# Who forms the three weight sums of a pair of feed-forward chunks: VectorE or GpSimd

## The edit

The three sums of each pair leave DVE's program and are written into GpSimd's, t1 ahead of the issue of the adding DMA, t2 and t4 behind it. The operands, the waits and the signals are the same; 12 pairs in three feed-forwards give 36 instructions. The list `DVE_SUMS` is renamed `PAIR_SUMS`.

```diff
             def weight_sums(f):
+                n0 = U_FFN[f]
+
+                def low_done(p, i):
+                    pool.wait_ge(low_ready, n0 + FFN_AT["P", p, i] + 1)
+
                 for p in PAIRS:
+                    pool.wait_ge(x11_in, 32 * pair_seq(f, p) + 32)
+                    pool.wait_ge(x12_in, 32 * pair_seq(f, p) + 32)
+                    if p > FIRST_PAIR:
+                        low_done(pair_before(p), 7)
+                    nc.gpsimd.tensor_tensor(t1_block(p), b12_block(p), X11, ALU.subtract).then_inc(t_ready, 1)
                     pool.wait_ge(t_ready, sums_made(f, p, 1))
                     block = b12_block(p).rearrange("p (k c) -> p k c", k=4)
                     for j in range(2):
                         src = FFN_W[f][j][4 * P:D, (p + 1) * FC:(p + 2) * FC]
                         pool.dma_start(block[:, :, j * FC:(j + 1) * FC], src.rearrange("(k p) c -> p k c", p=P), accum_op=ALU.add
                                        ).then_inc(t3_in, 16)
+                    pool.wait_ge(x22_in, 32 * pair_seq(f, p) + 32)
+                    if p > FIRST_PAIR:
+                        low_done(pair_before(p), 4)
+                    else:
+                        pool.wait_ge(sums_low, f + 1)
+                    nc.gpsimd.tensor_tensor(XT2, X22, t1_block(p), ALU.add).then_inc(t_ready, 1)
+                    pool.wait_ge(x21_in, 32 * pair_seq(f, p) + 32)
+                    low_done(p, 6)
+                    nc.gpsimd.tensor_tensor(XT2, X21, XT2, ALU.subtract).then_inc(t_ready, 1)
...
-                def t1(p):
-                    dve.wait_ge(x11_in, 32 * pair_seq(f, p) + 32)
-                    dve.wait_ge(x12_in, 32 * pair_seq(f, p) + 32)
-                    if p > FIRST_PAIR:
-                        low_done(pair_before(p), 7)
-                    nc.vector.tensor_tensor(t1_block(p), b12_block(p), X11, ALU.subtract).then_inc(t_ready, 1)
-
-                def t2(p):
...
-                    nc.vector.tensor_tensor(XT2, X22, t1_block(p), ALU.add).then_inc(t_ready, 1)
-
-                def t4(p):
...
-                    nc.vector.tensor_tensor(XT2, X21, XT2, ALU.subtract).then_inc(t_ready, 1)
...
                 gated(0, 1)
                 gated(0, 0)
-                t1(2)
                 down(0)
                 hiddenT(0)
                 sums_lows()
                 gated(1, 0)
-                t2(2)
                 low_of(2, 1)
                 gated(1, 1)
                 low_of(2, 5)
                 low_of(2, 6)
-                t4(2)
                 low_of(2, 2)
```

More of the change, by code:

```diff
@@ L69 @@
 PLAIN = (0, 1, 6)
-DVE_SUMS = (1, 2, 4)
+PAIR_SUMS = (1, 2, 4)
 def next_pair(p):
@@ L550, in sums_made @@
         def sums_made(f, p, i):
-            return len(DVE_SUMS) * pair_seq(f, p) + DVE_SUMS.index(i) + 1
+            return len(PAIR_SUMS) * pair_seq(f, p) + PAIR_SUMS.index(i) + 1
         def p2_unit(j):
@@ L1562, in pair_product_done @@
                     dve.wait_ge(unit_used, n0 + FFN_AT["P", p, i] + 1)
-                def low_done(p, i):
-                    dve.wait_ge(low_ready, n0 + FFN_AT["P", p, i] + 1)
-                def t1(p):
-                    dve.wait_ge(x11_in, 32 * pair_seq(f, p) + 32)
-                    dve.wait_ge(x12_in, 32 * pair_seq(f, p) + 32)
-                    if p > FIRST_PAIR:
-                        low_done(pair_before(p), 7)
-                    nc.vector.tensor_tensor(t1_block(p), b12_block(p), X11, ALU.subtract).then_inc(t_ready, 1)
-                def t2(p):
[L1576 to L1581, removed]
-                    nc.vector.tensor_tensor(XT2, X22, t1_block(p), ALU.add).then_inc(t_ready, 1)
-                def t4(p):
-                    dve.wait_ge(x21_in, 32 * pair_seq(f, p) + 32)
-                    low_done(p, 6)
-                    nc.vector.tensor_tensor(XT2, X21, XT2, ALU.subtract).then_inc(t_ready, 1)
                 def x_sums():
@@ L1669, in ffn @@
                 low_of(4, 1)
-                t1(4)
                 hiddenT(3)
                 down(3)
-                t2(4)
                 gate_of(2, f_C21, 4)
@@ L1678, in ffn @@
                 low_of(4, 6)
-                t4(4)
                 low_of(4, 2)
@@ L1687, in ffn @@
                 up(6, 1)
-                t1(7)
                 gate_of(4, f_C12, 2)
@@ L1694, in ffn @@
                 low_of(7, 1)
-                t2(7)
                 gated(6, 1)
@@ L1703, in ffn @@
                 low_of(7, 6)
-                t4(7)
                 low_of(7, 2)
@@ L1717, in ffn @@
                 gate_of(7, f_C22, 3)
-                t1(9)
                 down(8)
                 hiddenT(8)
-                t2(9)
                 low_of(9, 5)
@@ L1724, in ffn @@
                 low_of(9, 6)
-                t4(9)
                 low_of(9, 2)
```

## The computation

```python
def swiglu(h, w1, w3, w2):
    return (jax.nn.silu(h @ w1) * (h @ w3)) @ w2
# x = x + swiglu(rms_norm(x, g), w1, w3, w2), three times in all
```

## Baseline

| | before |
|---|---|
| median of 2 runs | 951.82 us |
| span of the profiled execution | 949.9 us |
| chain of work that ended last | PE 99% |
| PE busy | 942.9 us (99%) |
| DVE busy | 795.1 us (84%) |
| ScalarE busy | 578.5 us (61%) |
| GpSimd busy | 80.7 us (8%) |
| granted TensorE clock, all 40 slices | 0.9 or more of full speed |

### Profiler output for the unedited kernel

How to read it: one execution, slowest core, us unless ns; L and a number is a source line. 1 busy time by engine, 2 the same in 40 slices (tenths; PEclk the granted TensorE clock), 3 DMA queues, 4 the chain that set the end, 5 groups by cost and what they waited for, 6 DMA issues and landing times.

```text
span 949.9 us, 12049 instructions
## 1 busy us (share of the span) xinstructions
PE 942.9 (99%) x4719; PEld 786.6 (83%) x4719; DVE 795.1 (84%) x827; ACT 578.5 (61%) x611; POOL 80.7 (8%) x87
## 2 busy tenths in 40 slices
PE   8999999999999999999999999999999999999998
PEld 7878888888899888888888888888888888888887
DVE  5988999989866877999989887965885779999996
ACT  6566676576663655676666666565744456665672
POOL 3511101101000000101101021001010001101010
PEclk9999999999999999999999999999999999999999
DMA  8746888785464436879786365457255485987751
GB/s 303 263 134 210 245 305 226 203 284 133 153 223 136 155 112 220 244 252 258 199 280 163 116 219 182 171 182 218 93 198 196 164 275 139 318 236 208 256 133 45
DMA packets 125849, 191.14 MB, mean 201 GB/s; under 512 B 7256, under 2 KB 87520, under 8 KB 125792
## 3 DMA queue, kind: packets, MB, share of 16 engines
q1 hardware_dynamic: 110992, 172.59, 53.9%
q0 software_dynamic: 14496, 17.57, 10.5%
q10 hardware_dynamic: 304, 0.20, 0.1%
HBM read 189.29 MB, written 1.05 MB: 200 GB/s over the span
## 4 chain that ended last, share of the span: by engine, by line
PE 99%; DMA 0%; ACT 0%; issue 0%; DVE 0%; ACTq 0%
PE psum L2149 27%; PE psum L2150 26%; PE psum L2154 26%; PE psum L2293 4%; PE psum L2142 2%; PE psum L2144 2%; PE psum L2143 2%; PE psum L2684 1%; PE psum L2695 1%; PE psum L2685 1%; PE psum L2310 1%; PE psum L2718 1%; PE psum L2334 1%; PE psum L2746 1%; PE psum L2493 0%; DMA gains<-in_norm_mix_g 0%
## 5 line engine op out<-in xcount | busy, mean ns | idle before, releaser
L1399 DVE TENSOR_TENSOR low<-raw,high 128x2048 fp32r<-128x2048 f32 (+1 forms) x109 | 245.3, 2252 | 60.1 <-ACT high L849 60.1
L849 ACT ACTIVATE high<-raw 128x2048 fp32r<-128x2048 f32 (+1 forms) x112 | 211.6, 1890 | 83.8 <-PE psum L2154 69.1
L2149 PE MATMUL psum<-high,xh 128*128 128x512 f32 x596 | 237.1, 398 | 0.0
L2150 PE MATMUL psum<-high,xl 128*128 128x512 f32 x596 | 232.6, 390 | 0.0
L854 ACT ACTIVATE high<-arena 128x2048 fp32r<-128x2048 f32 x88 | 168.7, 1917 | 76.3 <-PE psum L2154 72.1
L1405 DVE TENSOR_TENSOR low<-arena,high 128x2048 fp32r<-128x2048 f32 x88 | 200.5, 2284 | 11.1 <-ACT high L854 11.1
L2154 PE MATMUL psum<-low,xh 128*128 128x512 f32 x596 | 155.4, 390 | 0.0
L2149 PEld LDWEIGHTS psum<-high,xh 128*128 128x128 f32 x596 | 112.0, 188 | 23.3 <-issue 0.7
L2154 PEld LDWEIGHTS psum<-low,xh 128*128 128x128 f32 x596 | 111.7, 188 | 23.6 <-issue 0.3
L2150 PEld LDWEIGHTS psum<-high,xl 128*128 128x128 f32 x596 | 112.0, 188 | 22.0
L2149 PE MATMUL psum<-high,mh 128*128 128x512 f32 x256 | 102.1, 399 | 0.0
(11 more groups left out here) (252 smaller groups left out, 1183.8 us busy)
## 6 DMA issues: line engine op xcount, KB each, us to landing
raw<-in_ffn_w SPq DMA_DIRECT2D x68, 512.0 KB, 6.5
arena<-in_ffn_w SPq DMA_DIRECT2D x64, 512.0 KB, 7.5
raw<-in_w_in SPq DMA_DIRECT2D x50, 512.0 KB, 4.6
raw<-in_od_w_qkv SPq DMA_DIRECT2D x24, 512.0 KB, 4.6
raw<-in_w_ffn_down SPq DMA_DIRECT2D x22, 512.0 KB, 6.4
arena<-in_ffn_w POOLq DMA_DIRECT2D x16, 512.0 KB, 7.5
arena<-in_w_ffn_gate SPq DMA_DIRECT2D x16, 512.0 KB, 6.5
arena<-in_w_ffn_up SPq DMA_DIRECT2D x16, 512.0 KB, 8.2
```

The lines of the kernel that those rows point to most:

```text
L849: nc.scalar.activation(high[:, n % RING, 0:cols], raw[:, r, 0:cols], ACT.Copy).then_inc(high_ready, 1)
L1399: nc.vector.tensor_tensor(low[:, n % RING, 0:cols], raw[:, RING_AT[n] % RING, 0:cols], high[:, n % RING, 0:cols].bitcast(F32), ALU.subtrac ...
L2149: nc.tensor.matmul(out, sh, wh, start=start, stop=False, skip_group_check=True)
L2150: nc.tensor.matmul(out, sl, wh, start=False, stop=False, skip_group_check=True)
```

## Forecast, written ahead of the run

TensorE was taken to set the pace, with 99% of the chain of waits; DVE's 82 us gain near 0, so 951.8 us less perhaps 0.2 us of hand-overs gives 951.6 us, between 950.3 and 955.0.

## Timing with the edit

Run time went up by 6.7%.

The changed kernel takes 1015.14 us (two runs, 1014.21 and 1016.07) against 951.82 us: a ratio of 1.0665, 95% interval 1.0634 to 1.0696, so 63 us slower. The forecast was 951.6 us.

A forecast was written before the change was run, and what follows sets the result against it.

The forecast's parts named there:

- PE sets the pace, and DVE's 82 us are off the path: In the first feed-forward's stretches TensorE is always busy; 36 sums of 2.29 us leave DVE, direct gain near 0.
- A sum on GpSimd was priced at 4.60 us: Each of the 36 moved sums takes 4.60 us on GpSimd, 166 us in all, on an engine busy 81 of 950 us.
- The 4.60 us were measured beside a busy DVE whose small operations kept their length: Ground for giving only 5% to DVE and GpSimd two-input operations slowing each other where they overlap.
- such meetings: Overlapping two-input operations of DVE and GpSimd slow each other: sums about 9.2 us, some 7 us lost per feed-forward, 973 us; chance 5%.
- The lateness of the sums: Sums end later on GpSimd; tightest in the first pair, where t2 has 3.6 us left before ScalarE reads it, t4 4.7.

## Review

### Why the prediction was wrong

**The main cause.** The 36 sums on GpSimd and DVE's operations with two SBUF inputs shut each other out. A DVE split of 2.28 us took up to 6.7 us, a gate product of 0.47 us up to 4.9 us, each ending about when GpSimd's sum had ended and its own work was done behind it. That put 123 us on operations that DVE had before, more than the 82 us it was relieved of. With the same sums on GpSimd and nobody reading them the kernel took 1014.0 us, against 1015.1 with the change and 951.8 before; with GpSimd fills at the same places, which write and do not read, and no sums, 952.3 us. So the loss is there when nothing waits for the sums, and gone without GpSimd's reads.

The Trainium skill, "SBUF — State Buffer", section "Who interferes with whom", states this rule: "A DVE instruction with two SBUF inputs contends with a GpSimd instruction that reads SBUF", not with one that only writes, and the pair is a lock held for the whole instruction. The traces agree on the inputs: begun inside a GpSimd sum, six DVE sums of 128x512 with one input in PSUM kept their 0.67 to 0.68 us, while splits with two SBUF inputs took up to 6.7 us; beside fills every kind of split took 2.28 us. They agree on the lock for the large operations, but not for small ones: in the kernel before, a split of 2.29 us ran in full during two GpSimd operations of 128x8 that lasted 4.40 us together. In the same section the Trainium skill says that the order of issue decides who waits. The trace of the changed kernel shows both orders. The sum that GpSimd began at 135.30 us, ahead of DVE's split, took 4.62 us, and the split waited. The one at 165.31 us began while DVE was in its splits, and took 6.54 us:

```profile
162.87 4.49 DVE L1424 TENSOR_TENSOR low<-arena,high 128x2048 fp32r<-128x2048 f32 x2
165.31 6.54 POOL L818 TENSOR_TENSOR arena<-arena 128x2048 f32<-128x2048 f32 x1 [15.19 <-DVE low L1424]
```

Two SBUF inputs are not the only case. A DVE scaling of 128x128 with one tensor input took 0.90 us in the changed kernel, where it began inside GpSimd's first split, against 0.23 us with the sums left out; three others took 1.37 us in the mean beside GpSimd fills, against 0.29.

**PE sets the pace, and DVE's 82 us are off the path: right.** With the sums left out on all engines DVE was busy for 718.0 us in place of 795.1, and the time was 952.3 us beside 951.5: no gain.

**A sum on GpSimd was priced at 4.60 us, the length of a GpSimd split of the same shape: right for a sum alone, and it was not the term that mattered.** The three kinds took 5.82, 4.79 and 5.62 us in the mean, and the added time fell on DVE's side of the meeting.

**The step that failed: "The 4.60 us were measured beside a busy DVE whose small operations kept their length".** From this the forecast took it that the two engines do not disturb each other, and put nothing for it into its sum. But DVE streamed one tensor per operation there. In the kernel before, GpSimd's first split of 128x2048 ran from 35.03 to 39.61 us, its second from 42.06 to 46.68; DVE's operations with two SBUF inputs near them all ran outside both. In the timeline of DVE before, the first two operations began while GpSimd was still at its first split, the others in the gap; the eight values that the first one takes from `small` are loaded by an instruction of their own:

```profile
39.10 0.28 DVE L1814 MATCH_REPLACE8 arena<-small,arena 128x128 f32<-128x128 f32 x1
39.41 0.28 DVE L1819 TENSOR_SCALAR arena<-arena 128x128 f32<-128x128 f32 x1
39.73 0.29 DVE L1820 SCALAR_TENSOR_TENSOR selbias<-arena,cst 128x128 fp32r<-128x128 f32 x1
...
40.45 1.53 DVE L1807 SCALAR_TENSOR_TENSOR arena<-arena,small 128x256 f32<-128x256 f32 x3
```

and those of GpSimd:

```profile
35.03 4.58 POOL L789 TENSOR_TENSOR low<-raw,high 128x2048 fp32r<-128x2048 f32 x1 [2.32 <-ACT high L849]
42.06 4.62 POOL L789 TENSOR_TENSOR low<-raw,high 128x2048 fp32r<-128x2048 f32 x1 [2.44 <-DVE arena L1807]
```

The rows that the forecast leaned on thus hold no meeting of the kind that the change creates, two engines each with two SBUF inputs. The same trace does hold one, 4 us earlier and overlooked. There GpSimd multiplied two blocks of 128x512, and of three like DVE operations with two SBUF inputs the first took 1.26 us and ended at 32.86, 0.15 us after GpSimd; the other two took 0.74 us together:

```profile
31.36 1.35 POOL L807 TENSOR_TENSOR poolw<-poolw,arena 128x512 f32<-128x512 f32 x1
31.60 1.26 DVE L1807 SCALAR_TENSOR_TENSOR arena<-arena,small 128x128 f32<-128x128 f32 x1
32.90 0.74 DVE L1807 SCALAR_TENSOR_TENSOR arena<-arena,small 128x128 f32<-128x128 f32 x2
```

The forecast gave such meetings 5%. It named that way, 973 us, but priced it mostly as a slower sum that comes too late to its reader, some 7 us per feed-forward. The held-up engine was DVE, whose program was full just where the sums stand, 18.00 of 18 us in the stretch from 132 us on, and where PE needs each split in turn. It cost 21 us per feed-forward.

**The lateness of the sums: judged harmless for a reason half wrong.** The forecast had t2 of the first pair (b22 + t1) end at 116.1 us on GpSimd, and gave it 3.6 us until ScalarE read it at 119.73. The operation there is the split of b21; ScalarE's order puts the split of t2 at 116.42, so 0.3 us was left, not 3.6. It held all the same. With the sums on DVE and their readers held back for 2.3 us more by GpSimd fills, as late as an undisturbed GpSimd sum, the kernel took 952.95 us beside 952.17; with 4.6 us more it took 975.97, so the slack ended between the two. The disturbed sums of the changed kernel lay between them as well, but with nobody reading them it took 1014.0 us, about 1 us less.

**What the loss consists of.** PE waited 42.8 us longer in all, and its busy time grew by 21.5 us with the same 4719 matmuls. By the mean granted clock of 0.983 some 17 us of that are the clock's, an estimate; the rest is open, and with readers held back by 4.6 us PE's busy time grew by 8.0 us at a clock of 1.000. After PE had stood nearly idle for 2 us the granted clock was 0.50, the lower level of 1.2 GHz, for a stretch of 2 us and 0.80 in the next: that idle time was paid for a second time. The Trainium skill, "TensorE: Matmul & The Clock Gate", section "What's actually happening", names these two levels, 1.2 and 2.4 GHz, tied to how busy the array has been; the rows at 0.50 and 1.00 agree.

### What to carry to other kernels

Before work moves from DVE to GpSimd, list what DVE runs at that time and where its inputs are. In these traces DVE operations with two tensor inputs in SBUF stood still until a large GpSimd operation that reads SBUF had ended, while those with an input in PSUM passed freely. GpSimd fills let the two-input operations pass, but held up a one-input scaling. A "no slowdown seen" in a trace counts only if the two kinds of operation did overlap there, so look through the whole trace for one meeting of the right kind: here a single DVE operation of 1.26 us among like ones of 0.35 gave the effect away. And an engine off the critical path is not free: here DVE was full where the sums stood, and its pauses of up to 4.4 us reached PE.

### What the runs showed of the hardware

- A GpSimd fill of 128x2048 float32 took 1.94 us in the mean and one of 128x512 0.53 us. A kernel with 209 us of the large ones took 952.29 us, and 952.31 without them.
- A DVE scaling of 128x128 float32 with one tensor input took up to 1.98 us beside GpSimd fills and 0.29 us without. While GpSimd issued the adding transfer of the changed kernel it took 0.45 to 0.50 us.
- A DVE split of 128x2048 kept its 2.29 us beside GpSimd operations of 128x8.
- A GpSimd subtraction whose two inputs are one and the same block took 3.60 us at the least, one of two blocks 4.57 us.
- A fall of TensorE's clock to 0.50 followed a stretch of 2 us in which PE was busy for 0.12 us.
